# First block of a two-block transformer: the residual kept with features on partitions, its norms applied late, six split pieces in flight, and another order of the mixers

## The diff under test

The residual is kept transposed (xT, features on partitions) through block 1: x is transposed once at the start and back once at the end, and the engines no longer meet between the layers. Each chunk of 128 features is scaled by the norm's gain and split (x2_hi, x2_lo) as soon as its sum is there, without the norm's factor. The sum of squares is eight matmuls with a matrix of -1 per norm. The factor itself is applied late: on the rows of sv and the d panels when they leave PSUM, on a second, normed split (xT_hi, xT_lo) that all later panels read, and for the MLP, where squared ReLU allows it, as its square after w_down. w_out and w_down become stationary operands in pieces of 128 columns (256 tokens moving). w_lo is written over the weight in its ring slot, and six pieces of w_hi have buffers. The mixers begin with sv, d0, d1, d2, and the other panels and small matmuls follow in a new order. The mix of the branches ends in four parts of two chunks where there were two of four.

```diff
...
-PIECES = 3
+PIECES = 6
 TINY = -3.0e38
...
+GROUPS = [(0, 3), (3, 3), (6, 1), (7, 1)]
+GROUP_OF = [0, 0, 0, 1, 1, 1, 2, 3]
+DOWN_ROWS = NF // ND
...
+        self.ring_lo = Room(nc, r.at).take("ring_lo", [P, SLOTS, SLOT], F32R)
         self.ring_t = r.take("ring", [P, SLOTS, SLOT])
         base = r.at
+        self.mixT = self.x[:, :, :].rearrange("p a (b t) -> p (a b) t", t=T)
+        self.dbig = self.mixT[:, 0:6, :]
...
+            for c0, n in THREES:
+                pieces(f"o{c0}", l, (f"o{c0}", l), n * P, engine="dve" if c0 == 6 else "pool")
+            for c0, n in UP_THREES:
+                pieces(f"u{c0}", l, (f"u{c0}", l), n * P)
+            for c0, n in THREES:
+                for r in range(DOWN_ROWS):
+                    pieces(f"n{c0}", l, (f"n{c0}", l, r), n * P)
...
-        hi, lo = (t[:, n % PIECES, 0:rows * cols].rearrange("p (a b) -> p a b", a=rows) for t in (self.w_hi, self.w_lo))
-        return hi, lo, self.ring.view(unit)
+        hi = self.w_hi[:, n % PIECES, 0:rows * cols].rearrange("p (a b) -> p a b", a=rows)
+        return hi, self.ring.view(unit, self.ring_lo)[:, a, b], self.ring.view(unit)[:, a, b]
...
-def pe_passes(pe, o, w, x, start, stop):
-    pe.matmul(o, w[0], x[0], start=start, stop=False)
...
+def pe_passes(pe, o, w, x, start, stop, shared=False):
+    pe.matmul(o, w[0], x[0], start=start, stop=False, skip_group_check=shared)
+    pe.matmul(o, w[0], x[1], start=False, stop=False, skip_group_check=shared)
+    return pe.matmul(o, w[1], x[0], start=False, stop=stop, skip_group_check=shared)
...
+def pe_squares(k, stage, l):
+    pe, ps = k.nc.tensor, k.ps
+    o = ps.take(pe, "ss", stage, l)
+    for g, (c0, n) in enumerate(GROUPS):
+        pe.wait_ge(*k.x_squared.at(stage, l, g))
+        for j in range(n):
+            last = pe.matmul(o[:, 0, 0:T], k.negone[:, :], k.sqr[g][:, j, :], start=c0 + j == 0, stop=c0 + j == ND - 1)
+    last.then_inc(*ps.full("ss", stage, l).up("ss", stage, l))
+    if stage == "mlp":
+        ps.give("ss", stage, l)
+def pe_rstd(k, l):
+    pe, ps = k.nc.tensor, k.ps
+    pe.wait_ge(*k.rstd.at("in", l))
+    o = ps.of("ss", "in", l)
+    for tt in range(NT):
+        last = pe.transpose(o[:, 1, tt * P:(tt + 1) * P], k.rb[:, tt * P:(tt + 1) * P], k.ident[:, :])
+    last.then_inc(*ps.full("ss", "in", l).up("rs", l))
+    ps.give("ss", "in", l)
...
 def pe_mixers(k, l):
...
+    def T_(name, stage=None):
+        pe_panel_T(k, l, name, PANEL[name][1], k.xT_hi, k.xT_lo, stage)
+    pe_panel_rows(k, l, "sv", k.x2_hi, k.x2_lo, "in")
+    pe_squares(k, "in", l)
+    pe_panel_rows(k, l, "d0", k.x2_hi, k.x2_lo)
+    pe_rstd(k, l)
+    pe_panel_rows(k, l, "d1", k.x2_hi, k.x2_lo)
+    pe_panel_rows(k, l, "d2", k.x2_hi, k.x2_lo)
+    T_("sq", "normed")
     T_("sk")
...
+    T_("hq0")
     pe_sb_weights(k, l, 0)
     pe_sb_scores(k, l, 1)
-    R_("d1")
+    T_("hq1")
...
+    pe_panel_rows(k, l, "hi", k.xT_hi, k.xT_lo)
+    pe_sb_values(k, l, 2)
+    pe_dsa_index(k, l, 1)
+    pe_panel_rows(k, l, "hs", k.xT_hi, k.xT_lo)
     T_("g0")
-    pe_dsa_index(k, l, 1)
+    pe_dsa_logits(k, l, 0)
...
 def pe_mlp(k, l):
...
-        o = ps.take(pe, "up", l, n)
-        for c in range(w):
-            q = k.first["w_up", l] + c0 + c
...
+        pe_panel_T(k, l, f"u{c0}", n * P, k.x2_hi, k.x2_lo, "mlp" if c0 == 0 else None)
+        if c0 == 0:
+            pe_squares(k, "mlp", l)
+    for c0, n in THREES:
+        name = f"n{c0}"
+        o = ps.take(pe, name, l)
+        for r in range(DOWN_ROWS):
+            for c in range(n):
+                q = k.first[name, l] + r * n + c
...
+                        pe.wait_ge(*k.hlo.at(l, j // 3))
+                    last = pe_passes(pe, spot(o, c, c0 == 6), (whi[:, d, :], wlo[:, d, :]),
+                                     (k.hid_hi[:, j, :], k.hid_lo[:, j, :]), j == 0 and (c0 == 6 or c != 1), j == NF - 1,
+                                     c0 < 6)
+                s, event = k.done(q)
...
+def act_x_part(k, stage, l, g, gain):
+    a, (c0, n) = k.nc.scalar, GROUPS[g]
+    for c in range(c0, c0 + n):
+        a.wait_ge(*x_ready(k, stage, l, c))
+        a.activation(k.x2_hi[:, c, :], k.xT[:, c, :], ACT.Copy, scale=gain[:, c:c + 1]).then_inc(*k.xhi.up(stage, l, c))
+    a.activation(k.sqr[g], k.xT[:, c0:c0 + n, :], ACT.Square).then_inc(*k.x_squared.up(stage, l, g))
+def act_normed_parts(k, l):
+    a, gain = k.nc.scalar, k.gains("norm_mix", l)
+    a.wait_ge(*k.mean.at("in", l))
+    a.activation(k.rb[:, :], k.rb[:, :], ACT.Sqrt).then_inc(*k.root.up("in", l))
+    for c in range(ND):
+        a.wait_ge(*k.x_normed.at(l, c // 4))
+        a.activation(k.xT_hi[:, c, :], k.mixT[:, c, :], ACT.Copy, scale=gain[:, c:c + 1]).then_inc(*k.xhi.up("normed", l, c))
...
+def act_scaled(k, l, name, dst):
+    a, ps = k.nc.scalar, k.ps
+    act_wait_panel(k, l, name)
+    a.wait_ge(*ps.dve("ss", "in", l).at("ss", "in", l))
+    n = PANEL[name][1]
+    for tt in range(NT):
+        i = a.activation(dst[:, tt, :], ps.of(name, l)[:, tt, 0:n], ACT.Copy, scale=k.rs[:, tt:tt + 1])
+    i.then_inc(*ps.act(name, l).up(name, l))
...
+def dve_x_lo(k, stage, l, c, gain):
     v = k.nc.vector
-    at = slice(h * 4, h * 4 + 4)
-    v.wait_ge(*k.xhi.at(key, l, h))
-    v.tensor_tensor(k.xT_lo[:, at, :], k.xT[:, at, :], k.xT_hi[:, at, :].bitcast(F32), ALU.subtract).then_inc(*k.xlo.up(key, l, h))
...
+def dve_mean(k, stage, l):
     v, ps = k.nc.vector, k.ps
+    v.wait_ge(*ps.full("ss", stage, l).at("ss", stage, l))
+    i = v.tensor_scalar(k.rb[:, :], ps.of("ss", stage, l)[:, 0, 0:T], -1.0 / D, EPS, ALU.mult, ALU.add)
+    if stage == "in":
+        i.then_inc(*k.mean.up("in", l))
+    else:
+        i.then_inc(*ps.dve("ss", stage, l).up("ss", stage, l))
+def dve_normed_parts(k, l):
+    v, ps, gain = k.nc.vector, k.ps, k.gains("norm_mix", l)
+    dve_mean(k, "in", l)
+    v.wait_ge(*k.root.at("in", l))
+    v.reciprocal(k.rb[:, :], k.rb[:, :]).then_inc(*k.rstd.up("in", l))
+    v.wait_ge(*k.rstd.at("in", l))
     for h in range(2):
-        v.wait_ge(*ps.act("turn", turn_key, h).at("turn", turn_key, h))
-        v.wait_ge(*ps.dve("turn", turn_key, h).at("turn", turn_key, h))
-        dve_xlo(k, key, l, h)
+        at = slice(4 * h, 4 * h + 4)
+        v.tensor_tensor(k.mixT[:, at, :], k.xT[:, at, :], k.rb[:, :].unsqueeze(1).broadcast_to((P, 4, T)), ALU.mult).then_inc(
+            *k.x_normed.up(l, h))
+    for c in range(ND):
+        v.wait_ge(*k.xhi.at("normed", l, c))
...
+        g = k.gate[:, 2 * ND + 2 * s:2 * ND + 2 * s + 2, :]
+        i = v.tensor_tensor(g, tiles(ps.of("br", l, 2, h))[:, 2 * b:2 * b + 2, :], g, ALU.mult)
+        if b:
+            i.then_inc(*ps.dve("br", l, 2, h).up("br", l, 2, h))
+            v.wait_ge(*ps.dve("br", l, 2, h).at("br", l, 2, h))
+        else:
+            dve_step(k, i)
+            v.wait_ge(*k.mix_pool.at(l, h))
+        v.tensor_tensor(k.mixT[:, at, :], k.mixT[:, at, :], g, ALU.add).then_inc(*k.mix_dve.up(l, s))
+        if s:
+            low(s - 1)
+    low(3)
...
 def dve_mlp(k, l):
...
+    for c in range(ND):
+        g = group_end(c)
+        if g is not None:
+            c0, n = GROUPS[g]
+            name = f"o{c // 3 * 3}"
+            s, event = k.done(q + c)
+            v.wait_ge(*s.at(*event))
+            y = ps.of(name, l)[:, 0:1, 0:T] if c == 6 else ps.of(name, l)[:, 1:2, 0:T] if c == 7 else tiles(ps.of(name, l))[:, 0:3, :]
+            i = v.tensor_tensor(k.xT[:, c0:c0 + n, :], k.xT[:, c0:c0 + n, :], y, ALU.add)
+            i.then_inc(*(k.x_added.up("mlp", l, g) if g == 2 else ps.dve(name, l).up(name, l)))
+            for b in range(c0, c0 + n):
...
         v.tensor_tensor(t, t, t, ALU.mult).then_inc(*k.squared.up(l, n))
+        if n == 1:
+            dve_mean(k, "mlp", l)
+            v.wait_ge(*ps.dve("ss", "mlp", l).at("ss", "mlp", l))
...
-        lo_piece(k, v, q + j + PIECES)
...
+    for j in range(NF):
+        g = down_group(j)
+        if g is not None:
+            c0, n = GROUPS[g]
+            name = f"n{c0 // 3 * 3}"
+            s, event = k.done(q + j)
+            v.wait_ge(*s.at(*event))
+            y = ps.of(name, l)[:, c0 - 6:c0 - 5, 0:T] if n == 1 else tiles(ps.of(name, l))[:, 0:3, :]
+            t = k.down_tmp[g]
+            i = v.tensor_tensor(t, y, k.rb[:, :].unsqueeze(1).broadcast_to((P, n, T)), ALU.mult)
+            if c0 == 6:
+                dve_step(k, i)
+            else:
+                i.then_inc(*ps.dve(name, l).up(name, l))
+                v.wait_ge(*ps.dve(name, l).at(name, l))
+            v.tensor_tensor(k.xT[:, c0:c0 + n, :], k.xT[:, c0:c0 + n, :], t, ALU.add).then_inc(*k.x_added.up("in", l + 1, g))
+            if l + 1 < DEPTH:
+                for b in range(c0, c0 + n):
+                    dve_x_lo(k, "in", l + 1, b, k.gains("norm_mix", l + 1))
+        if q + j + PIECES < len(k.pieces) and k.pieces[q + j + PIECES][3] == "dve":
+            lo_piece(k, v, q + j + PIECES)
...
```

(186 more changed lines are left out.)

371 lines of the change are left out of this document (179 added, 192 removed).

## What the kernel has to compute

```python
def rms_norm(x, gain):
    xf = x.astype(jnp.float32)
    y = xf * lax.rsqrt(jnp.mean(xf * xf, axis=-1, keepdims=True) + EPS)
    return (y * gain.astype(jnp.float32)).astype(x.dtype)
...
def hybrid_mixer(h, w_in_l, qn, kn, lb, onorm, w_sb_l, w_dsa_l, w_hg_l, w_out_l):
    (sq, sk, sv, dq, dk, dv, iq, ik, iw, hq, hf, hi, hg,
     g_sb, g_dsa, g_hg) = jnp.split(h @ w_in_l, _split_points(), axis=-1)
    y_sb = stick_breaking_attention(heads(sq, N_SB), heads(sk, N_SB), heads(sv, N_SB)).reshape(B, T, W_SB) @ w_sb_l
    q = partial_rope(rms_norm(heads(dq, N_DSA), qn), pos)
    k = partial_rope(rms_norm(dk[:, :, None, :], kn), pos)[:, :, 0]
...
    y_dsa = dsa_attention(q, k, dv, q_i, k_i, iw).reshape(B, T, W_DSA) @ w_dsa_l
    o = hgrn2(heads(hq, N_HG), heads(hf, N_HG), heads(hi, N_HG), lb.reshape(N_HG, HG_DK))
    o = rms_norm(o, onorm) * jax.nn.silu(heads(hg, N_HG))
    y_hg = o.reshape(B, T, W_HV) @ w_hg_l
    mixed = jax.nn.sigmoid(g_sb) * y_sb + jax.nn.sigmoid(g_dsa) * y_dsa + jax.nn.sigmoid(g_hg) * y_hg
    return mixed @ w_out_l
...
    for l in range(DEPTH):
        h = rms_norm(x, norm_mix[l])
        x = x + hybrid_mixer(h, w_in[l], qn_dsa[l], kn_dsa[l], lbs[l], hgrn_onorm[l],
                             w_br_sb[l], w_br_dsa[l], w_br_hgrn[l], w_out[l])
        h2 = rms_norm(x, norm_mlp[l])
        x = x + jnp.square(jax.nn.relu(h2 @ w_up[l])) @ w_down[l]
```

## The kernel as it stood

| | |
|---|---|
| time, median of 3 | 2186.68 us (2186.3 to 2193.51) |
| the profiled execution | 2186.26 us, span 2185.0 us |
| TensorE busy | 1899.5 us, 87% of the span |
| VectorE, ScalarE, GpSimd busy | 769.8, 647.6, 331.8 us |
| mean granted TensorE clock | 0.953 |
| chain that ended last | PE 68%, DMA 12%, DVE 8%, ACT 6% |
| block 1, by the trace | about the first 1030 us |

### Profiler output for the unedited kernel

The page is one execution under the profiler, slowest core; times in us unless marked ns, Lnnn a source line. Parts: engine busy times, 40 slices in busy tenths (PEclk is TensorE's granted clock), DMA queues, the critical chain, the costliest instruction groups (busy, mean ns, idle before and its releaser), DMA issues.

```text
span 2185.0 us, 28493 instructions
## 1 busy us (share of the span) xinstructions
PE 1899.5 (87%) x12290; PEld 1339.9 (61%) x12290; DVE 769.8 (35%) x1165; ACT 647.6 (30%) x942; POOL 331.8 (15%) x201
## 2 busy tenths in 40 slices
PE   6977989998977998997999869998888877999887
PEld 6867869987876878985667545434333545344242
DVE  1464555643275555643533530101001542101011
ACT  4645544534654625533121210000001231000001
POOL 6645420003655520000000100000000000000000
PEclk9989999999998999998899989999999998999999
DMA  6323444544322434554413069999999138999995
GB/s 212 125 87 107 153 136 145 177 180 146 131 97 97 155 111 152 182 197 124 136 61 123 0 249 404 403 404 403 403 403 362 49 127 313 404 404 403 405 403 226
DMA packets 192389, 480.64 MB, mean 220 GB/s; under 512 B 6017, under 2 KB 86216, under 8 KB 192201
## 3 DMA queue, kind: packets, MB, share of 16 engines
q1 hardware_dynamic: 191049, 476.27, 58.7%
q0 software_dynamic: 800, 1.44, 0.3%
q10 hardware_dynamic: 416, 1.11, 0.1%
HBM read 477.76 MB, written 1.05 MB: 219 GB/s over the span
## 4 chain that ended last, share of the span: by engine, by line
PE 68%; DMA 12%; DVE 8%; ACT 6%; issue 3%; POOL 1%; SPq 1%; DVEq 0%; ACTq 0%; POOLq 0%
PE psum L1253 11%; PE psum L475 10%; PE psum L477 10%; PE psum L476 10%; PE psum L1233 6%; PE psum L885 4%; DMA more_ring<-in_exp_w_down 4%; DMA ring<-in_exp_w_down 3%; PE psum L1052 3%; DMA ring<-in_exp_w_up 3%; PE psum L568 2%; PE psum L900 2%; DMA more_ring<-in_exp_w_up 2%; POOL w_lo L1864 1%; ACT w_hi L1352 1%
## 5 line engine op out<-in xcount | busy, mean ns | idle before, releaser
L475 PE MATMUL psum<-xT_hi,w_hi 128*128 128x256 f32 x1120 | 328.8, 294 | 46.1 <-issue 30.2
L1352 ACT ACTIVATE w_hi<-ring 128x1024 fp32r<-128x1024 f32 (+3 forms) x268 | 264.8, 1002 | 348.8 <-PE psum L477 348.5
L476 PE MATMUL psum<-xT_lo,w_hi 128*128 128x256 f32 x1120 | 325.0, 290 | 0.0
L477 PE MATMUL psum<-xT_hi,w_lo 128*128 128x256 f32 x1120 | 324.6, 290 | 0.0
L1864 POOL TENSOR_TENSOR w_lo<-ring,w_hi 128x1024 fp32r<-128x1024 f32 (+3 forms) x130 | 287.8, 2232 | 155.8 <-ACT w_hi L1352 150.2
L1253 PE MATMUL psum<-more_ring,low 128*32 128x512 f32 x576 | 252.1, 593 | 16.0 <-DMA more_ring<-in_exp_w_down 9.6
L475 PEld LDWEIGHTS psum<-xT_hi,w_hi 128*128 128x128 f32 x1120 | 223.6, 200 | 51.5 <-issue 47.9
L1864 DVE TENSOR_TENSOR w_lo<-ring,w_hi 128x1024 fp32r<-128x1024 f32 x138 | 169.1, 1225 | 189.6 <-ACT w_hi L1352 189.6
L476 PEld LDWEIGHTS psum<-xT_lo,w_hi 128*128 128x128 f32 x1120 | 223.7, 200 | 0.0
L477 PEld LDWEIGHTS psum<-xT_hi,w_lo 128*128 128x128 f32 x1120 | 223.3, 199 | 0.0
L1253 PEld LDWEIGHTS psum<-more_ring,low 128*32 128x32 f32 x576 | 61.7, 110 | 190.6 <-issue 180.2
(11 more groups left out here) (356 smaller groups left out, 2608.6 us busy)
## 6 DMA issues: line engine op xcount, KB each, us to landing
more_ring<-in_exp_w_gate SPq DMA_DIRECT2D x48, 1536.0 KB, 20.2
more_ring<-in_exp_w_down SPq DMA_DIRECT2D x48, 1536.0 KB, 19.3
ring<-in_exp_w_up SPq DMA_DIRECT2D x32, 1536.0 KB, 19.3
more_ring<-in_exp_w_up SPq DMA_DIRECT2D x32, 1536.0 KB, 19.4
ring<-in_w_in SPq DMA_DIRECT2D x26, 1536.0 KB, 6.5
ring<-in_w_up SPq DMA_DIRECT2D x20, 1536.0 KB, 7.1
ring<-in_w_down SPq DMA_DIRECT2D x20, 1536.0 KB, 6.3
ring<-in_exp_w_gate SPq DMA_DIRECT2D x16, 1536.0 KB, 21.1
```

What stands on the lines that cost most here:

```text
L475: pe.matmul(o, w[0], x[0], start=start, stop=False)
L476: pe.matmul(o, w[0], x[1], start=False, stop=False)
L477: return pe.matmul(o, w[1], x[0], start=False, stop=stop)
L1352: a.activation(hi, u[:, r, c], ACT.Copy).then_inc(*k.whi.up(n))
```

## A guess before measuring

Block 1, the first 1030 us, was taken as bound by TensorE: about 66 us go, about 22 us come, leaving 44 us, less 5 us for possible new gaps in the mixers. Forecast 2148 us, range 2105 to 2178.

## Measured

The change makes the kernel slower: 2299.22 us median (2296.02 to 2302.88), against 2189.82 us for the kernel before in the same runs, a ratio of 1.05 (95% interval 1.0483 to 1.0518). The prediction was 2148 us.

What follows compares the result with a forecast made beforehand.

Steps and rivals of the forecast that it cites:

- the new order of the mixers: In block 1's mixers: effect could not be priced; new gaps from VectorE's selection and GpSimd's splits possible, 5 us taken off.
- the strongest way to the other side: Mixers wait more for VectorE and GpSimd, some 30 us a layer, gains eaten, 2200 us; slower by over 0.5%: 0.06.
- The waits for the rows of the norm: TensorE's waits for xn in block 1, the start's among them: about 26 of 32.1 us go.
- The waits for the split of the activations: TensorE's waits for xT_lo: 22 of 23.7 us go, as a chunk is split while others are being multiplied.
- Half of the 20.1 us for the split of the weights: TensorE's waits in the mixers for w_lo: half of 20.1 us goes, through deeper buffers.
- The 30.2 us put down to issue: TensorE's waits put down to issue, 30.2 us: the prediction could not price what happens to them.
- Some 8 us of clock at the joints: At block 1's joints, at 0.66 and 0.83 of full speed: about 8 us over both layers go.
- The sums of squares, 13 us: Added TensorE work for the norms: 32 unsplit fp32 matmuls of 256 columns, about 0.4 us each, 13 us.
- 6 us for w_down and w_out in narrower matmuls: w_down in 256 columns at w_up's pace, two matmuls in 0.233 us for one in 0.225; with w_out adds 6 us.
- 3 us for the transposition back: At the end of block 1, before block 2: transposing back adds 3 us.
- VectorE's selection: In the mixers: may make new gaps, as may GpSimd's splits; not priced separately, 5 us taken off for the mixers.

## Looking back

### Why the prediction was wrong

In the HGRN mixer each of eight levels (128, 64, 32, ... 1) goes the same way: VectorE writes its arguments, ScalarE takes the exponential, VectorE multiplies queries and keys by it, and TensorE multiplies the products. Panels of gates of the input projection, which TensorE multiplies and ScalarE evicts by a sigmoid, stand between the levels.

The main cause of the measured outcome (2299 us where the kernel before takes 2190) is the order of ScalarE's and VectorE's queues in these levels. At five of them the change put the exponential behind the eviction of the gate panel which TensorE multiplies just ahead of that level. Before, the exponential of a level that follows a panel stood ahead of that panel's eviction, and ran while TensorE multiplied. Now TensorE finishes a panel, and waits while ScalarE splits a weight piece, evicts the gate and takes the exponential, with two table loads of 1.28 us, and VectorE multiplies. The stretch of the levels grew from 61 to 126 us in layer 0, and TensorE's idle time in it from 3.7 to 49.1 us. Moving the levels one gate panel earlier in those two queues, with TensorE's order and all else kept, took the changed kernel from 2299 to 2197.5 us (1.0041 of the kernel before). Taking the same lead away from the kernel before, in ScalarE's queue alone, made it 2251 us from 2187. How much of the 102 us is ScalarE's order and how much VectorE's was not separated. The trace shows VectorE's part at four levels: at 64 and 32 the arguments stand behind a product that waits 14.7 and 14.2 us for TensorE, and at 4 and 1, where no gate is in the way, ScalarE waits for the arguments.

The step that failed is the one that said the new order of the mixers can't be priced, and took off 5 us for it. It was the largest term: 65 us a layer in the levels alone. As the strongest way to the other side the prediction had the mixers wait more for VectorE and GpSimd, some 30 us a layer and 2200 us, and it gave a time slower by over 0.5% a chance of 0.06. It had the place right and half the size, and the engines in part: TensorE stands still for VectorE's product, 108.2 us in block 1, and VectorE for ScalarE's exponential, while the waits for GpSimd's splits fell to 2.1 us. The two kernels' lists of steps show the loss, though not its size: the changed TensorE's reads big 128, gate panel 3, big 64, and ScalarE's reads level 128, gate 3, level 64. Where a panel stands ahead of a level in both, TensorE can't begin the level until the panel has ended, been evicted, and the exponential been taken. In the kernel before, ScalarE's list reads level 64, gate 4, where TensorE's reads gate panel 4, big 64.

Point by point:
- The waits for the rows of the norm, 26 us to go: right, none is left in block 1.
- The waits for the split of the activations, 22 of 23.7 us to go: wrong. 21.7 us remain at the split of the mixed branches ahead of w_out and 6.6 us at the split without the norm's factor. Part of it was the depth: with six pieces ScalarE split w_out's second panel ahead of the mixed branches and waited 7.07 us for it. With that moved, and the levels earlier, the time fell to 2184.4 us (0.9977 of the kernel before) and the 21.7 us to 10.5.
- Half of the 20.1 us for the split of the weights: too little, 2.1 us are left. With the levels earlier, going back to three pieces cost 21 us (2218.9 us). Depth alone did not cause the loss: three pieces in the changed order gave 2306 us.
- The 30.2 us put down to issue, which the prediction could not price: none is left in block 1.
- Some 8 us of clock at the joints: won in part. At the layer's end the granted clock is now 1.00 (570 to 600 us); at w_out it is still 0.53 from 360 to 370 us.
- The sums of squares, 13 us: 15.1 us of TensorE in the trace after (11.0 and 4.1 us). That it came so near is in part luck: the trace has two records for each of the 32 matmuls, some 0.24 us each, where the prediction counted one of 0.4 us.
- 6 us for w_down and w_out in narrower matmuls: none in w_down. From the start of its first matmul to that of its last it takes 88.9 us in layer 0 before and 89.2 after. w_out takes 33.1 us in layer 0 in the same measure, where it took 23.3: it waits 5.5 us for the split once it has begun, and its granted clock is 0.77 against 0.93. What the width alone does there was not separated.
- 3 us for the transposition back: the end of block 1 is 1.8 us longer.
- VectorE's selection, named as a possible new gap and not priced: TensorE now waits 21.2 us for the weights of the sparse attention (its softmax), which follow that selection, where the kernel before waits 1.3 us. With three pieces in flight this wait is 7.4 us in the changed order and 6.3 us with the levels earlier, while 47.7 and 50.5 us of waits for the split weights come in. So the order alone does not set it; no run separates the two.

So the gains at the front are real, 14.3 and 26.5 us in the two layers. Even with both queues mended only some 5 us of them stay (2184.4 us, 0.9977 of the kernel before); most of the rest goes to the longer levels' stretch, part of which is work moved into it. Which of the remaining waits sets that is open: splitting three weight pieces behind level 16's exponential and not ahead of it changed nothing (2186.2 us).

The Trainium skill, PSUM — Partial Sum Buffer, section Engine vs sequencer instructions, says that the queues of ScalarE, VectorE and GpSimd are strict FIFO. The trace agrees: VectorE waited up to 12.5 us for an exponential whose argument it had written, while ScalarE's queue held a gate in front of it. VectorE's waits for an exponential in layer 0 (total, times, longest), before from 150 to 300 us and after from 160 to 370 us, where they are its largest group:

```profile
DVE gate L2088 <- ACT gate L1489: 10.5, 8, 2.6
...
DVE gate L2237 <- ACT gate L1576: 51.8, 8, 12.5
```

The Trainium skill, ScalarE: Activation LUTs, section Table sets: the hidden batching unit, says to batch calls by table set. The trace shows the loads, five ahead of gates and five ahead of levels in this stretch, 1283 ns each, and eight of the ten stand in its chain of waits. The kernel before has eleven at the same two places, and in its chain from 205 to 270 us only two of them stand. Batching them was not tried.

### What to carry to other kernels

Compare the engines' queues pairwise, producer against consumer, at each place where a diff moves an item: a small step that the consumer needs after panel n should stand ahead of the eviction of panel n in the producer's queue. A change of order can't be left unpriced because it adds no work; TensorE lost 4 to 13.5 us at each of seven levels here. When a prefetch is made deeper, look at which eviction now carries it and whether the slot it asks for is free by then.

### What the runs showed of the hardware that was not expected

Matmuls of 128 x 256 in w_down cost no more per column than those of 128 x 512: 88 in 10 us (0.114 us each) against 44 or 45 (0.225 us each), while w_up of the kernel before, also with 256 columns, had 86 in 10 us (0.116 us). In the kernel after w_up has 88 too, so the pace of w_up in the kernel before, from which the prediction took 0.233 us for two matmuls, is not set by the width alone. A row of the kernel after, in w_down of layer 0:

```profile
500.00:510.00 10.00, 10.00 (x88) 10.00 (x87) 4.71 (x4) 3.25 (x4) 0.00 (x0) 1.00 0.48 159
```

Where TensorE stood still for most of a slice, its clock was at the lower of its two levels: 0.97 us busy in the 10 us from 240 us on, at a granted clock of 0.50 (1.2 GHz). In the levels' stretch the mean of 0.77 is part of why busy time grew there from 57 to 77 us.
